# Prefix decays from plain f32 products instead of split ones, in a decoder block on eight cores

## What was changed

The decays are formed by products in plain f32, straight from `e_la`, with one product per mask in place of two. The copy to `la_hi` and the subtraction to `la_lo` go, with their semaphores; the masks are kept in plain f32. TensorE now waits for `e_la` itself, and VectorE waits for the decay products before it overwrites a buffer of `e_la`.

```diff
@@ GpSimd
-                if 1 <= i <= PT:
-
-                    j = i - 1
-                    pool.wait_ge(e_gh, i)
-                    if j == 0:
-                        gl_v.wait(pool, f"pick{L[-1]}")
-                    if j >= 2:
-                        pool.wait_ge(ep_r, j)
-                    pool.tensor_tensor(la_lo[:, j % 2], e_la[:, j % 2], la_hi[:, j % 2].bitcast(F32), ALU.subtract).then_inc(ep_gl, 1)
@@ ScalarE
-                if 1 <= i <= PT:
-                    ev_g.wait(act, "la", j)
-                    if j >= 2:
-                        act.wait_ge(ep_r, j)
-                    act.activation(la_hi[:, j % 2], e_la[:, j % 2], ACT.Copy).then_inc(e_gh, 1)
@@ VectorE, earlier_gate
-                    dve.wait_ge(ep_gl, i - 1)
+                    dve.wait_ge(ep_r, i)
@@ TensorE, earlier_decays
-                pe.wait_ge(ep_gl, i + 1)
+                ev_g.wait(pe, "la", i)
...
-                terms = [(upto_r, i - 1)] * (i > 0) + [(later_r, i)]
+                terms = [(upto_c, i - 1)] * (i > 0) + [(later_c, i)]
                 for n, (mask, j) in enumerate(terms):
-                    pe.matmul(bank[2][:, 0:DK], mask[:], la_hi[:, j % 2], start=i == 0, stop=False, skip_group_check=True)
-                    ins = pe.matmul(bank[2][:, 0:DK], mask[:], la_lo[:, j % 2], start=False, stop=n == len(terms) - 1, skip_group_check=True)
+                    ins = pe.matmul(bank[2][:, 0:DK], mask[:], e_la[:, j % 2], start=i == n == 0, stop=n == len(terms) - 1,
+                                    skip_group_check=True)
                 ins.then_inc(ep_r, 1)
```

More of the change, by code:

```diff
@@ L201, in build_program @@
         ones = r.put("ones", [P])
-        later_r = r.put("later_r", [P], F32R)
-        upto_r = r.put("upto_r", [P], F32R)
+        later_c = r.put("later_c", [P])
+        upto_c = r.put("upto_c", [P])
         a2 = r.put("a2_sb", [DK])
@@ L306, in build_program @@
         masks = r_m.put("masks_sb", [(len(LEVELS) + 1) * NM], U8)
-        la_lo = r_m.restart().put("la_lo", [2, DK], F32R)
         sog = r_m.restart().put("sog", [CT, OWN])
@@ L311, in build_program @@
         xrs = r_s.put("xrs", [TH])
-        la_hi = r_s.restart().put("la_hi", [2, DK], F32R)
         csq = r_s.restart().put("csq01", [2, OWN])
@@ L386, in build_program @@
         e_g = Line(sem("e_g"), ["abs", "exp", "ln"])
-        e_e, e_aT, e_h, e_gh = sem("e_exp"), sem("e_aT"), sem("e_kdhi"), sem("e_gatehi")
+        e_e, e_aT, e_h = sem("e_exp"), sem("e_aT"), sem("e_kdhi")
         ev_g = Line(sem("ev_g"), ["min", "la"])
@@ L391, in build_program @@
         ev_k = sem("ev_k")
-        ev_lo, ep_gl = sem("ev_kdlo"), sem("ep_gatelo")
+        ev_lo = sem("ev_kdlo")
         CONV_STEPS = [1, 2, 5, 3]
@@ L603, in _ @@
             set_v.wait(act, "ones")
-            for name, to, of in (("later", later_r, later), ("upto", upto_r, upto)):
+            for name, to, of in (("later", later_c, later), ("upto", upto_c, upto)):
                 set_a.done(act.activation(to[:], of[:], ACT.Copy), name)
```

## The program it belongs to

```python
h = rms_norm(x, g_mix[l]) * (1.0 + sc1) + sh1
proj = h @ w_in[l]
log_a = jax.nn.log_sigmoid(a_low @ w_a2[l] + b_a2[l]) / GATE_TAU
# in every chunk of the scan
cum = jnp.cumsum(ai, axis=2)
new_state = jnp.exp(cum_last[:, :, 0, :, None]) * state + jnp.einsum(
    'bhld,bhle->bhde', ki * jnp.exp(cum_last - cum), vi)
```

## Baseline

| What | Value |
|---|---|
| Time before, median of 3 runs | 533.71 us (529.63 to 559.72) |
| Time of the profiled execution | 531.74 us |
| Its span on the slowest core | 530.2 us |
| Prefix tiles, first to last decay product | 139.7 to 260.1 us |
| Busy in 200 to 210 us: TensorE, VectorE, ScalarE, GpSimd | 9.46, 9.96, 6.96, 2.62 us |
| TensorE clock granted in 200 to 210 us | 0.81 |
| Copy to `la_hi` (ScalarE), median | 0.42 us |
| Subtraction to `la_lo` (GpSimd), median | 1.74 us |
| One GpSimd sum of `e_dec`, at 206.85 us | 0.91 us |

### Its profile

How to read it: one execution, slowest core, us unless ns; L and a number is a source line. 1 busy time by engine, 2 the same in 40 slices (tenths; PEclk the granted TensorE clock), 3 DMA queues, 4 the chain that set the end, 5 groups by cost and what they waited for, 6 DMA issues and landing times.

```text
span 530.2 us, 9715 instructions; the slowest of 8 cores (522.3 to 530.2 us)
## 1 busy us (share of the span) xinstructions
PE 462.3 (87%) x2962; PEld 420.3 (79%) x2962; DVE 405.8 (77%) x620; ACT 271.9 (51%) x463; POOL 50.7 (10%) x43
## 2 busy tenths in 40 slices
PE   1719979998699999999987987899999999999991
PEld 0419979997598988888977766799999999999990
DVE  1787799968988799999994485688667776876537
ACT  1306759443457467666656725543635354353514
POOL 0002000000231131322300001200000000000003
PEclk9999988787677688889989999999999999999997
DMA  8999877562466556653323871399769977886302
GB/s 215 328 315 336 274 213 239 176 222 81 139 220 205 166 188 199 197 160 119 120 82 119 302 234 61 89 333 321 259 219 297 312 247 238 273 276 212 107 0 80
DMA packets 30148, 108.32 MB, mean 204 GB/s; under 512 B 3457, under 2 KB 4114, under 8 KB 29842
## 3 DMA queue, kind: packets, MB, share of 16 engines
q1 hardware_dynamic: 29106, 104.04, 60.5%
q10 hardware_dynamic: 992, 3.67, 2.0%
HBM read 106.64 MB, written 1.05 MB: 203 GB/s over the span
## 4 chain that ended last, share of the span: by engine, by line
PE 58%; DVE 16%; issue 13%; ACT 5%; DMA 4%; DVEq 1%; ACTq 1%; POOLq 0%; POOL 0%; SPq 0%
PE bank L1699 22%; PE bank L1348 9%; PE bank L1349 8%; PE bank L1350 8%; DMA ada<-ada 4%; DVE conv L1114 4%; DVE lo L865 2%; PE bank L1524 2%; PE bank L1434 2%; PE bank L1611 1%; DVE acc L882 1%; DVE e_ka L1158 1%; PE bank L1511 1%; PE bank L1363 1%; DVE e_la L1130 1%
## 5 line engine op out<-in xcount | busy, mean ns | idle before, releaser
L865 DVE TENSOR_TENSOR lo<-raw,hi 128x1024 fp32r<-128x1024 f32 x123 | 149.1, 1230 | 52.6 <-ACT hi L560 52.6
L560 ACT ACTIVATE hi<-raw 128x1024 fp32r<-128x1024 f32 x123 | 126.9, 1050 | 61.3 <-PE bank L1350 47.1
L1699 PE MATMUL bank<-h_hi,hi 128*128 128x256 f32 x352 | 98.4, 280 | 4.0 <-POOL h_lo L546 2.3
L1699 PE MATMUL bank<-h_hi,lo 128*128 128x256 f32 x352 | 98.0, 278 | 0.0
L1699 PE MATMUL bank<-h_lo,hi 128*128 128x256 f32 x352 | 97.9, 278 | 0.0
L1699 PEld LDWEIGHTS bank<-h_hi,hi 128*128 128x128 f32 x352 | 66.1, 188 | 5.7 <-issue 4.5
L1699 PEld LDWEIGHTS bank<-h_lo,hi 128*128 128x128 f32 x352 | 66.6, 189 | 0.9
L1699 PEld LDWEIGHTS bank<-h_hi,lo 128*128 128x128 f32 x352 | 66.2, 188 | 0.0
L1038 DVE SCALAR_TENSOR_TENSOR pacc<-ada_sb,cact,pacc 128x1024 f32<-128x1024 f32 x42 | 53.9, 1282 | 10.9 <-DMA ada_sb<-ada 9.7
L1114 DVE SCALAR_TENSOR_TENSOR conv<-u,vecs_sb,conv 128x256 f32<-128x256 f32 x120 | 56.5, 521 | 0.0
L1348 PE MATMUL bank<-h_hi,hi 128*128 128x256 f32 (+1 forms) x136 | 43.0, 316 | 3.5 <-DVE lo L865 3.3
(11 more groups left out here) (230 smaller groups left out, 970.6 us busy)
## 6 DMA issues: line engine op xcount, KB each, us to landing
ada_sb<-ada SPq DMA_DIRECT2D x48, 512.0 KB, 5.4
raw<-wfi SPq DMA_DIRECT2D x44, 512.0 KB, 4.9
raw<-wfo SPq DMA_DIRECT2D x22, 512.0 KB, 4.7
raw<-win SPq DMA_DIRECT2D x21, 512.0 KB, 5.9
ada<-ada SPq DMA_DIRECT2D x16, 512.0 KB, 6.6
raw<-xt SPq DMA_DIRECT2D x14, 512.0 KB, 4.1
raw<-xn SPq DMA_DIRECT2D x14, 512.0 KB, 4.2
raw<-wout SPq DMA_DIRECT2D x8, 512.0 KB, 3.8
```

The source lines that it names most:

```text
L560: act.activation(hi[:, n % SPLIT], raw[:, n % RAW], ACT.Copy).then_inc(split_hi, 1)
L865: dve.tensor_tensor(lo[:, n % SPLIT], raw[:, n % RAW], hi[:, n % SPLIT].bitcast(F32), ALU.subtract).then_inc(split_lo, 1)
L1699: ins = pe.matmul(bank[f % 3][:, o:o + OWN], w_part[:, s, c], h_part[:, k], start=o == k == n == 0, stop=k == KD - 1 and n == 2, skip_grou ...
```

## Expected

VectorE was taken to set the pace of the prefix tiles, about 9.1 us each, with TensorE 0.5 us behind. VectorE's relief and TensorE's load were to about cancel, giving no change, 534 us, range 526 to 541 us.

## Measured

Run time went up by 1.5%.

The time went from 533.61 to 540.05 us (medians of four runs each, 539.95 to 540.26 after). The ratio is 1.0146, with a 95% interval of 1.0092 to 1.0201; it compares fast runs alone and leaves out one slow run of the kernel before, of 559.72 us. A second comparison, where nearly all cores had about the same granted clock, gave 537.66 beside 530.49 us, a ratio of 1.0141 (1.0109 to 1.0174). The change makes the kernel slower by about 1.4%, or 7 us.

The account below looks back on a forecast made before the run.

Parts of the forecast that it names:

- the shorter chain from the logarithms to the decays gains nothing: Prefix tiles: the decays already start right behind the transpose, so dropping the copy and subtraction before them gives nothing directly.
- plain products cost about 0.7 us more per tile on TensorE: Decays on TensorE: four passes of 0.26 us, 1.04 us, plus some 0.3 us for change of kind, against 0.62 us.
- TensorE's 0.5 us of idle time takes most of it: Idle time before TensorE's transpose absorbs most of the added 0.7 us; 0.2 us over some 11 tiles remains, about 2 us.
- the 0.5 us that e_dec had to spare on VectorE: The exponential comes 0.7 us later; e_dec on VectorE, with about 0.5 us to spare, may then wait.
- less work on GpSimd may take 0.5 us per tile off VectorE: Five convolution steps behind e_ka: with GpSimd relieved and its e_dec sum moved, up to 0.5 us per tile may go.
- No change, 534 us, with a range of 526 to 541 us: Whole kernel: forecast 534 us; chances 0.12 faster by over 2%, 0.77 within 2%, 0.11 slower by over 2%.
- two terms that were to cancel: Prefix tiles: VectorE's relief, up to 0.5 us per tile, and TensorE's load, about +0.7 us per tile, about cancel.
- The way to slower that was named: Delay runs through transpose, decays, exponential and e_dec, GpSimd giving nothing back: 0.8 us over 14 tiles, 11 us, so 545 us.
- growth of the decays by 1.0 us: In the strongest way to slower, each plain pass on TensorE takes 0.37 us instead, so the decays grow by 1.0 us.

## Afterwards

### Why the prediction missed the slowdown

The main cause: the change lengthened one loop through three engines in two places. The loop runs from e_ka on VectorE over TensorE's transpose and decays, ScalarE's exponential and the hi copy of the next x tile behind it, back to VectorE's split of that tile and on to the next e_ka. At a granted clock of 0.81 the first part of it, from e_ka to the split, went from 3.45 to 3.83 us, because the plain products put the exponential and the copy later. The second part, from the split to the next e_ka, went from 5.72 to 6.12 us, because GpSimd's sum of e_dec, freed of the subtraction ahead of it, now ran beside the split, which went from 1.23 to 1.62 us. That makes 9.95 instead of 9.17 us per tile. With the sum held back and the hi copy moved ahead of the exponential, the same plain products ran at 8.98 us per tile at a granted clock of 1.00, where the kernel before took 9.05 and the changed one 9.74 us, and the kernel took 528.10 us, less than the 529.92 us of the kernel before.

- **That the shorter chain from the logarithms to the decays gains nothing** was right. The decays started behind the transpose before and after the change, so the copy and subtraction that went had not been waited for.

- **That plain products cost about 0.7 us more per tile on TensorE** was right in kind and somewhat too large. It was the sum of 0.42 us for four passes of 0.26 us in place of 0.62 us, and of 0.3 us for the change of kind, which no row was given for. What it calls a pass is a record of the trace, two to a product. Measured were 0.30 us in the decays and 0.22 us in the three products behind them, 0.52 us in all, and the chain to the exponential grew by 0.38 us. "FP8 and Floating Point Precision", section "TensorE Precision Notes", of the Trainium skill says that a true f32 product takes four passes through the array. The trace agrees roughly: two plain products and three split ones behind them took 1.54 us, which at 0.13 us for each split one leaves 0.57 us for a plain one, 4.3 times as long.

- **That TensorE's 0.5 us of idle time takes most of it** was the step that failed first. The price was set against the slack of TensorE, and against the 0.5 us that e_dec had to spare on VectorE. The nearest deadline was one operation further on: the hi copy follows the exponential in ScalarE's order, and in the kernel before it ended at 209.57 us for a split that started at 209.67 us. That distance is no slack, as it is 0.11 us where VectorE waits for the copy. So VectorE did not set the pace alone, as the prediction had it: at a clock of 0.81 the copy had nothing to spare, and all of the 0.38 us came through. The plain products alone put into the kernel before took 9.39 instead of 9.05 us per tile at a granted clock of 1.00, and 533.31 instead of 529.92 us, with VectorE waiting 0.27 us for that copy in a tile.

- **That less work on GpSimd may take 0.5 us per tile off VectorE** was the second failure. The convolution steps did fall from 2.60 to 2.06 us, but they end in a wait, so nothing came of it. That GpSimd's sum would move was seen; where it would land was not asked. It landed on the split, which went from 1.23 to 1.62 us on the loop. Dropping the subtraction alone, with split products, made the kernel slower: 532.80 instead of 529.92 us. Holding the sum back in the changed kernel brought the split back to 1.23 us and the time to 532.43 us. "SBUF — State Buffer", section "Who interferes with whom", of the Trainium skill says that a VectorE instruction with two SBUF inputs contends with a GpSimd instruction that reads SBUF, and that the order of issue decides which one is held up. The traces agree with both: where the sum started 0.19 us ahead of the split, the split took 0.41 us more than its 1.21 us. Where the split started first, at 205.08 us in the kernel before, it took 1.22 us, and GpSimd's subtraction of 205.15 us took 1.74 us, where the shortest of the 14 subtractions took 0.73 us.

- **No change, 534 us, with a range of 526 to 541 us.** The range held 540.05 us, near its upper end and by luck, since the forecast of no change was wrong: of two terms that were to cancel, the relief became a second loss. The way to slower that was named, 0.8 us per tile, had nearly the right size per tile (0.78 us at the lower clock, 0.69 us at 1.00), but for half a reason: its whole price was put on the products, and half of it was the displaced sum. Its growth of the decays by 1.0 us does not follow from its own figures either: four passes of 0.37 us less 0.62 us are 0.86 us, or 1.16 us with the 0.3 us for the change of kind.

A small rest is left over. The two parts gave 1.0058 and 1.0046 one by one and 1.0141 together, 0.0037 or about 2 us more than their sum, though per steady tile they nearly add up: 0.34 and 0.32 us beside 0.69 us. When the changed kernel was run again, three tiles on its slowest core took 10.12 to 10.59 us instead of 9.74, and in each of them the granted clock had fallen to 0.50 after TensorE had idled for about 1.7 us. These three tiles together are 1.9 us longer than steady ones. With the products alone the idle time was 1.29 us in the tile that was looked at, and on that core the clock stayed at 1.00 from 150 to 245 us; with the subtraction alone dropped the clock fell in some tiles too. That the falls make up the whole rest was not tried.

### What to carry to other kernels

Where an engine works through a fixed order, look past the operation that consumes a result to what is queued behind it, and measure the slack of each: the least of them decides. A short distance between a result and its use can be the handoff and no slack; compare it with the same distance where the consumer is known to wait. When work is taken off an engine, ask what then starts earlier, and which operation of another engine it will run beside; a wait that holds unimportant work back can be worth more than the work that was removed.

### What the runs showed of the hardware that was not expected

- A GpSimd sum of 0.73 us costs VectorE about 0.4 to 0.5 us in both places where it was put: 1.62 instead of 1.21 us on a split that it started 0.19 us ahead of, and 2.53 instead of 2.05 us on five convolution steps. Moving the sum did not remove its price, but beside the convolution steps VectorE had time for it.
- The granted clock of TensorE fell to 0.50 in single tiles after some 1.7 us without work before the transpose, though the engine was otherwise busy (84 of 95 us from 150 to 245 us on core 7 of the changed kernel). Not every such gap did it: with the subtraction alone dropped, the clock fell after 1.72 us before the transpose at 204.93 us and stayed at 1.00 after 1.71 us before the one at 195.56 us. At the low level two plain products took longer: the records of 0.67 and 0.59 us read 1.00 and 1.06 us.
